# A ninth expert chunk place, an output projection by column halves, and an expert loop written out

## What was changed

The scratch that the program sets aside for dynamic DMA is cut to 512 bytes, and `ring` gets a seventh slot. The slot holds `ada3` in the layer's opening and then is the first place of a ring of nine. Chunk 0 is issued after unit `w7`, chunk 1 after `w11`, ahead of `wo0`. `w_out` is laid out by column halves, the projection's outer loop is over the halves, and `wo0` is used up with tile `wo2_0`. The transposes, logits and squares of the second norm are put in the new order. The expert loop is written out on every engine, and the indices of its slices are constants.

```
-NSLOT = 6
+NSLOT = 7
+SPARE, HIGH, LOW = 6, 7, 8
-        FIXED = {"ada0": 4, "ada2": 5, "ada1": 1, "ada3": 2, "ada11": 3}
+        FIXED = {"ada0": 4, "ada2": 5, "ada1": 2, "ada3": SPARE, "w0": 0, "ada11": 3}
-            last_tile.update(wo0="wo2_1", wo1="wo2_1")
+            last_tile.update(wo0="wo2_0", wo1="wo2_1")
-            PLACE = (4, 7, 6, 5, 1, 2, 0, 3)
+            PLACE = (SPARE, 4, LOW, 5, HIGH, unit_at["wo0"][0], unit_at["wo1"][0], unit_at["ada10"][0], unit_at["ada11"][0])
             RING = len(PLACE)
...
+                def first_chunk(x):
+                    s = PLACE[x]
+                    if s == SPARE:
+                        used_up(sp, "ada3")
...
                     elif name == "w7":
                         prompt_kv()
+                        first_chunk(0)
+                    elif name == "w11":
+                        first_chunk(1)
                 sp.wait_ge(S["out_kv"], base("out_kv") + 64)
-                for x in range(RING - 1):
...
+                for x in range(2, RING - 1):
+                    first_chunk(x)
...
-                for t in range(TT):
-                    for half in range(2):
+                for half in range(2):
+                    landed(pe, f"wo{half}")
+                    wo = slot(f"wo{half}", CH)
+                    for t in range(TT):
                         ps = open_tile(pe, f"wo{t}_{half}")
...
-                            wo = slot(f"wo{k // 4}", D)
-                            ins = nc.tensor.matmul(ps[:, :], MRG[:, k, t * P:(t + 1) * P],
-                                                   wo[:, k % 4, half * CH:(half + 1) * CH], start=(k == 0), stop=(k == KT - 1))
+                            ins = nc.tensor.matmul(ps[:, :], MRG[:, k, t * P:(t + 1) * P], wo[:, k, :],
+                                                   start=(k == 0), stop=(k == KT - 1))
                         close_tile(ins, f"wo{t}_{half}")
+                logits(1, 0)
+                logits(1, 1)
                 logits(2, 0)
-                idle_products(T.at["wo2_0"][0], 1)
...
-                with sp.Fori(0, NE // GRP - 1) as g:
-                    for n in range(GRP * PER):
...
+                for x in range(RING, NE * PER):
+                    used_place_of(x - RING)
+                    fetch(sp, x, chunk(l, x // PER, x % PER))
...
-                with pe.Fori(0, NE // GRP) as g:
+                for g in range(NE // GRP):
...
-    nc = _bacc.Bacc("TRN2", target_bir_lowering=False, num_devices=1)
+    nc = _bacc.Bacc("TRN2", target_bir_lowering=False, num_devices=1, dynamic_dma_scratch_size=512)
```

More of the change, by code:

```diff
@@ L320, in build @@
         land = [sem(f"land{s}") for s in range(NSLOT)]
-        e_land = [sem(f"e_land{s}") for s in range(8)]
+        e_land = [sem(f"e_land{s}") for s in range(9)]
         full = [sem(f"full{b}") for b in range(8)]
@@ L328, in build @@
             x_mixed=6, b_high=32, b_rest=32, br_high=4, br_rest=4, rest_in=16, grow_in=64, sink_in=16, cache_in=64, nab_in=16,
-            nab_ready=1, u_zero=1, sc_ready=3, dve_step=42, route_step=13, conv_step=62, rope_ready=3, scores_done=6,
+            nab_ready=1, u_zero=1, sc_ready=3, dve_step=42, route_step=11, conv_step=62, rope_ready=3, scores_done=6,
             scores_read=6, nmax_ready=6, exps_done=7, p_ready=6, pv0=6, pv1=6, high_act=4, rest_pool=4, high_dve=4,
@@ L332, in build @@
             n2_rs=3, n2_xn=3, wr_in=16, wrm_ready=2, router_max=1, router_exp=1, wk_prompt=2, aff_ready=1, affg_ready=1,
-            cum_ready=1, sel_ready=5, selg_ready=5, e_pair=48, e_down_half=16, silu_done=32, x_done=12, prompt_part=8, op_full=3, op_free=2,
+            cum_ready=1, sel_ready=4, selg_ready=4, e_pair=48, e_down_half=16, silu_done=32, x_done=12, prompt_part=8, op_full=3, op_free=2,
             op_prm=1, op_mod=2, op_gain=1, op_sq=3, op_sd=3, op_rs=3, op_xn=3)
@@ L552, in layer @@
             PER = PAIRS + 2
-            PLACE = (4, 7, 6, 5, 1, 2, 0, 3)
+            PLACE = (SPARE, 4, LOW, 5, HIGH, unit_at["wo0"][0], unit_at["wo1"][0], unit_at["ada10"][0], unit_at["ada11"][0])
+            assert sorted(PLACE) == list(range(9))
             RING = len(PLACE)
@@ L563, in fetch @@
                 s, landing = PLACE[x % RING], e_land[x % RING]
-                if s == 7:
+                if s == LOW:
                     sp.dma_start(low_slot, src[:, 0:3 * D]).then_inc(landing, 16)
@@ L567, in fetch, with chunk_landed @@
                 else:
-                    sp.dma_start(high_slot if s == 6 else ring[:, s, :], src).then_inc(landing, 16)
+                    sp.dma_start(high_slot if s == HIGH else ring[:, s, :], src).then_inc(landing, 16)
             def chunk_row(x, r):
                 s = PLACE[x % RING]
-                if s == 7:
+                if s == LOW:
                     return low_slot[:, r * D:(r + 1) * D] if r < 3 else C[:, FIRST:FIRST + D]
[L575 to L580, removed]
+                return (high_slot if s == HIGH else ring[:, s, :])[:, r * D:(r + 1) * D]
+            def chunk_landed(pe, x):
+                at = x % RING
+                a_layer = len(range(at, NE * PER, RING))
+                pe.wait_ge(e_land[at], (32 if PLACE[at] == LOW else 16) * (l * a_layer + x // RING + 1))
             E = BankTurns()
@@ L822, in prompt_kv @@
                                      src[:, h0 * HD:(h0 + nh) * HD].rearrange("p (h d) -> p h d", d=HD)).then_inc(S["out_kv"], 16)
+                def first_chunk(x):
+                    s = PLACE[x]
+                    if s == SPARE:
+                        used_up(sp, "ada3")
+                    elif s == 4:
+                        copied(sp, f"o{len(ATT) - 1}")
+                    elif s == LOW:
+                        take(sp, parts[-1][0])
+                    elif s == 5:
+                        take(sp, f"p{GATE_ORDER[-1]}_{KT - 1}")
+                    elif s == HIGH:
+                        sp.wait_ge(S["gate_add"], base("gate_add") + 3 * KT)
+                    else:
+                        used_up(sp, latest[s])
+                    fetch(sp, x, chunk(l, x // PER, x % PER))
                 for name, s in units[5:]:
@@ L1115, in mixer_tensor @@
                             ada_small(ADA_AT[idx - 1])
-                landed(pe, "wo0")
-                landed(pe, "wo1")
                 pe.wait_ge(S["gate_add"], base("gate_add") + 3 * KT)
                 def transposed(t, j):
-                    pe.wait_ge(S["x_mixed"], base("x_mixed") + 2 * t + j + 1)
+                    pe.wait_ge(S["x_mixed"], base("x_mixed") + TT * j + t + 1)
                     ps = open_tile(pe, f"y{t}_{j}")
@@ L1159, in mixer_tensor @@
                 between = {(0, 0): [router_bias],
[L1160 to L1164, removed]
-                for t in range(TT):
-                    for half in range(2):
+                           (1, 0): [router_bias_spread, lambda: transposed(0, 0)],
+                           (2, 0): [lambda: transposed(1, 0)],
+                           (0, 1): [lambda: transposed(2, 0)],
+                           (1, 1): [lambda: transposed(0, 1)],
+                           (2, 1): [lambda: transposed(1, 1), lambda: logits(0, 0), lambda: logits(0, 1)]}
+                for half in range(2):
+                    landed(pe, f"wo{half}")
+                    wo = slot(f"wo{half}", CH)
+                    for t in range(TT):
                         ps = open_tile(pe, f"wo{t}_{half}")
@@ L1321, in square_root @@
                     nc.scalar.activation(SD[:, t:t + 1], MS[:, t:t + 1], ACT.Sqrt).then_inc(S["n2_sd"], 1)
+                for t in range(TT):
+                    transposed_copy(t)
                 for t in range(TT - 1):
-                    transposed_copy(t)
                     if t:
                         normalise(t - 1)
-                    act.wait_ge(S["x_mixed"], base("x_mixed") + 2 * t + 2)
+                    act.wait_ge(S["x_mixed"], base("x_mixed") + TT + t + 1)
                     nc.scalar.activation(XN[:, t, :], X[:, t, :], ACT.Square, accum_out=SS[:, t:t + 1]).then_inc(S["n2_sq"], 1)
                     square_root(t)
-                transposed_copy(TT - 1)
                 normalise(TT - 2)
@@ L1333, in mixer_scalar @@
                     cols = slice(half * CH, (half + 1) * CH)
-                    act.wait_ge(S["x_mixed"], base("x_mixed") + 2 * TT - 1 + half)
+                    act.wait_ge(S["x_mixed"], base("x_mixed") + TT * (half + 1))
                     nc.scalar.activation(XN[:, TT - 1, cols], X[:, TT - 1, cols], ACT.Square,
@@ L1563, in mixer_vector @@
                                             ALU.mult).then_inc(S["wrm_ready"], 1)
-                for i, (t, half) in enumerate((t, h) for t in range(TT) for h in range(2)):
+                for i, (t, half) in enumerate((t, h) for h in range(2) for t in range(TT)):
                     ps = take(dve, f"wo{t}_{half}")
@@ L1579, in mixer_vector @@
```

(43 more changed lines are left out.)

## The computation

```
for l in range(2):
    h   = rms_norm(x, norm1_g[l]) * (1 + sc1) + sh1
    z   = h @ w_in[l]                               # 4 mixers + 4 gates of 1024 channels
    x  += g1 * (sum_n sigmoid(gate_n) * (branch_n @ w_branch[l, n])) @ w_out[l]
    h   = rms_norm(x, norm2_g[l]) * (1 + sc2) + sh2
    aff = softmax(h @ w_router[l])                  # 16 experts
    g, idx = top_k(aff.T, cap)                      # 16 prompt and 32 sample tokens each
    for e in range(16):
        y = (silu(h[idx[e]] @ w_e_gate[l, e]) * (h[idx[e]] @ w_e_up[l, e])) @ w_e_down[l, e]
        x[idx[e]] += g2 * g[e] * y
y = rms_norm(x, final_norm_g)
```

## The kernel as it stood

| | before |
|---|---|
| time, median of 3 runs (us) | 1713.14 (1710.33 to 1713.35) |
| span of the profiled execution (us) | 1706.9 |
| PE busy | 1579.2 us, 93% |
| DVE, ACT, POOL busy | 503.5, 489.0, 317.2 us |
| weight and data traffic | 536.29 MB, mean 314 GB/s |
| chain that ended last | PE 69%, DMA 22%, DVE 4%, ACT 3% |

### Profiler output for the unedited kernel

How to read it: one execution, slowest core, us unless ns; L and a number is a source line. 1 busy time by engine, 2 the same in 40 slices (tenths; PEclk the granted TensorE clock), 3 DMA queues, 4 the chain that set the end, 5 groups by cost and what they waited for, 6 DMA issues and landing times.

```text
span 1706.9 us, 20743 instructions
## 1 busy us (share of the span) xinstructions
PE 1579.2 (93%) x8271; PEld 937.4 (55%) x8271; DVE 503.5 (29%) x856; ACT 489.0 (29%) x892; POOL 317.2 (19%) x180
## 2 busy tenths in 40 slices
PE   7999999999999899799899999999999998988986
PEld 4988899944333233243279888997533432432422
DVE  3723444423120121021157334543321211112113
ACT  4335454214112121020153455431321211211211
POOL 1544456400000000000035444552000000000000
PEclk9999999999999999999999999999999999999999
DMA  9624333558999999999994433356499999999995
GB/s 382 229 99 157 149 148 148 202 242 323 425 428 427 428 427 427 428 427 428 424 399 149 141 117 148 148 189 248 184 399 429 426 427 429 426 427 429 427 429 246
DMA packets 52357, 536.29 MB, mean 314 GB/s; under 512 B 13616, under 2 KB 14024, under 8 KB 20296
## 3 DMA queue, kind: packets, MB, share of 16 engines
q1 hardware_dynamic: 52296, 535.43, 76.5%
HBM read 533.05 MB, written 2.36 MB: 314 GB/s over the span
## 4 chain that ended last, share of the span: by engine, by line
PE 69%; DMA 22%; DVE 4%; ACT 3%; issue 1%; SPq 0%; DVEq 0%; ACTq 0%
PE psum L940 22%; PE psum L1719 17%; DMA ring<-in_w_e_down 12%; DMA ring<-in_w_e_gu 9%; PE psum L1748 7%; PE psum L1173 5%; PE psum L1103 3%; PE psum L1687 3%; PE psum L1765 2%; PE psum L697 2%; DMA ring<-in_w_ada 1%; PE psum L1076 1%; PE psum L691 1%; PE psum L1055 1%; ACT WSR L1192 1%
## 5 line engine op out<-in xcount | busy, mean ns | idle before, releaser
L940 PE MATMUL psum<-HTH,WSR 128*128 128x384 f32 x1536 | 412.4, 342 | 2.3 <-ACT arena L620 1.6
L1719 PE MATMUL psum<-ring,arena 128*64 128x512 f32 x1536 | 344.8, 596 | 37.0 <-DMA ring<-in_w_e_gu 35.2
L940 PEld LDWEIGHTS psum<-HTH,WSR 128*128 128x128 f32 x1536 | 279.8, 188 | 16.1 <-issue 12.5
L878 POOL TENSOR_TENSOR WSR<-ring,WSR 128x1024 fp32r<-128x1024 f32 x92 | 223.9, 2433 | 258.0 <-ACT WSR L1192 257.9
L940 PE MATMUL psum<-HTL,WSR 128*128 128x384 f32 x768 | 259.0, 337 | 0.0
L1719 PEld LDWEIGHTS psum<-ring,arena 128*64 128x64 f32 x1536 | 105.3, 137 | 256.1 <-issue 188.4
L1898 DVE TENSOR_TENSOR arena<-arena,psum 64x512 f32<-64x512 f32 x64 | 44.2, 690 | 508.0 <-ACT arena L1802 508.0
L1192 ACT ACTIVATE WSR<-ring 128x1024 fp32r<-128x1024 f32 x96 | 101.6, 1059 | 288.1 <-PE psum L940 286.8
L1748 PE MATMUL psum<-ring,arena 128*64 128x512 f32 x768 | 172.8, 596 | 3.7 <-DMA ring<-in_w_e_down 3.7
L940 PEld LDWEIGHTS psum<-HTL,WSR 128*128 128x128 f32 x768 | 144.3, 188 | 1.0 <-issue 1.0
L1802 ACT ACTIVATE arena<-psum 64x512 f32<-64x512 f32 x64 | 37.6, 588 | 348.0 <-PE psum L1719 347.3
(11 more groups left out here) (218 smaller groups left out, 1620.4 us busy)
## 6 DMA issues: line engine op xcount, KB each, us to landing
ring<-in_w_e_gu SPq DMA_DIRECT2D x96, 2048.0 KB, 28.2
ring<-in_w_e_down SPq DMA_DIRECT2D x48, 2048.0 KB, 31.1
ring<-in_w_ada SPq DMA_DIRECT2D x24, 2048.0 KB, 9.6
ring<-in_w_in SPq DMA_DIRECT2D x22, 2048.0 KB, 8.2
arena<-in_w_e_gu SPq DMA_DIRECT2D x16, 2048.0 KB, 30.4
arena<-in_w_e_gu SPq DMA_DIRECT2D x16, 1536.0 KB, 23.3
arena<-in_w_e_down SPq DMA_DIRECT2D x8, 2048.0 KB, 23.7
arena<-in_w_e_down SPq DMA_DIRECT2D x8, 1536.0 KB, 28.4
```

The costliest lines, as they stand in the source:

```text
L878: nc.gpsimd.tensor_tensor(WSR[:, 1, i % 2], part_src(i), WSR[:, 0, i % 2].bitcast(F32), ALU.subtract).then_inc(S["w_rest"], 1)
L940: ins = nc.tensor.matmul(ps[:, 0:TOK], WSR[:, w, i % 2, k, :], x[:, k, :], start=(k == 0 and w == 0 and x is HTH), stop=(k == KT - 1 and w ...
L1719: ins = nc.tensor.matmul(pb[half][64 * m:64 * m + 64, :], XE[:, k, j, :], w[:, half * CH:(half + 1) * CH], start=(k == 0), stop=(k == KT - 1))
```

## Forecast, written ahead of the run

The prediction took the weight stream at 428 GB/s to bound the expert stages. It summed 1713.1 - 9.8 (ring) + 0 (projection, routing) + 1.5 (loop loads) = 1704.8 us and predicted 1704.5 us, range 1699 to 1710.5.

## Measured

Faster: a run takes 0.69% less time than it did.

The changed kernel takes 1698.56 us (median of 4 runs, 1697.11 to 1701.45) where the kernel before took 1711.74 us (4 runs, 1709.89 to 1713.35) beside it. The ratio is 0.9931, with a 95% interval of 0.9917 to 0.9944: faster by 0.69%, 11.8 us on 1711.7. The profiled spans are 1706.9 us before and 1695.0 us after, 11.9 us apart, so the two traces hold the whole difference.

The account below looks back on a forecast made before the run.

Parts of the forecast that it names:

- the gain is capped by the ring: Expert stages: nine chunks instead of eight are in when the first place comes free, saving 4.9 us a layer, 9.8 in all.
- before the change the ring is full when the first place comes free: Projection to first chunk used up: 20.5 us suffice for the four missing chunks at 4.9 us each, filling the ring of eight.
- the new order of the projection and the tail of the routing are worth 0: Output projection and routing: PE's work stays as it was and the routing's tail about where it was, 0 us.
- the written-out loop costs 1.5 us of instruction loads: Expert loop: added instruction loads take DMA time inside the bound stage, half of the earlier loads' 3 us, so +1.5 us.
- The way that the forecast gave for a slower end: Expert stages: PE stalls at instruction loads beyond its slack, costing 15 us net, about 1718 us; slower was given 0.05.

## Looking back

### Why the prediction was right in its main term and wrong in two others

The change made the kernel 0.69% faster (interval 0.56 to 0.83%), and the main cause is the ninth place of the chunk ring. In the expert stages the weight stream at 427 GB/s is the bound, and it can start no more chunks ahead than there are places. With the last place alone taken out of the changed kernel the ratio to the kernel before went from 0.9931 to 0.9990, 10.1 us, and its two expert stages, read from the use of the first chunk (chunk 0) to the last down product, became 5.2 and 4.8 us longer. One 2 MB chunk takes 4.9 us.

- **Forecast: the gain is capped by the ring, one chunk or 4.9 us a layer.** Right. The stretch from the use of chunk 0 to the last down product went from 440.05 and 438.89 us to 434.95 and 434.62. With chunks 0 and 1 issued at the end of the mixer instead of early the ratio stayed (0.9916, interval 0.9900 to 0.9933) and so did the stages (434.99 and 434.56 us), since the DMA engines had room during the projection anyway.
- **Forecast: before the change the ring is full when the first place comes free.** Nearly. The DMA share was still 0.99 from 400 to 410 us, while with column halves and eight places it was 0.27. The stages of that kernel, 440.17 and 439.42 us, are 1.6 and 1.5 us shorter than those of the kernel before with its loop written out (441.76 and 440.89 us). So bytes brought in ahead had a small worth of their own; whether all of the 1.5 us is that, or the places' new order has a part, no run separates.
- **Forecast: the new order of the projection and the tail of the routing are worth 0.** This is a step that failed. From the projection's start to the use of chunk 0 the kernel needs 68.20 us instead of 70.38, in both layers, because PE's wait of 1.15 us for the residual add and a filler product of 0.89 us, which only keeps PE busy, are gone. The wait could have been read off the trace of before. With the projection put back to token tiles the ratio was 0.9969 instead of 0.9931: the column halves bring 6.5 us, of which the trace of that kernel places 4.4 us ahead of chunk 0 and 1.5 us in the stages.
- **Forecast: the written-out loop costs 1.5 us of instruction loads.** Right in what it blamed, too small in size. Written out alone it made the kernel before 5.1 us slower (1.0030, interval 1.0020 to 1.0040). On SyncE, ACT and DVE alone it cost nothing (1.0003), on PE alone 4.3 us (1.0025). The estimate took half of the 3 us of DMA time that the page of the profile gives to the loads of before. The bytes were foreseen about right, 0.40 MB more on 0.70, but within 400 us of the first stage 0.20 MB of added loads went with 0.54 MB less of weights. That is 1.3 of the 1.71 us by which this stage grew. The loss comes in steps: one chunk arrives 1.7 us late, and the stage does not catch up. Why it is more than the bytes, and the 1.4 us outside the stages, are not explained.

The terms add up. Written out, the loop costs 5.1 us (1.0030). Column halves, two chunks more before the last projection tile, the places' new order and the smaller scratch together, still with eight places, bring 6.8 us (to 0.9990), and the ninth place 10.1 us (to 0.9931): 11.8 us, as measured, against 8.3 forecast. The column halves measured alone, with nine places, are 6.5 of the 6.8, so, within intervals of some 2 us, nothing is left that would need the smaller scratch as a cause; it was not run alone.

The forecast time of 1704.5 us stood on a time before of 1713.1; the ratio on that base gives 1701.3 us, inside the range of 1699.0 to 1710.5, while the changed kernel's own median of 1698.56 us lies half a microsecond under it, in runs where the kernel before took 1711.7. That the sum came closer than its terms is luck: the two errors, -6.5 and +3.6 us, have opposite signs.

The way that the forecast gave for a slower end, PE stalling at each load, is not in the trace. In the middle of the first stage (440 to 840 us) PE is busy for 361.27 us before and 361.16 with PE alone written out, and it waits for weights for 24.6 and 23.7 us.

The Trainium skill, "Runtime: NRT & Kernel Launch", section "Instruction fetch mechanics", says that an engine streams its instructions in 16 KiB blocks through a DMA queue of its own and that crossing a block's boundary is mostly hidden. The changed kernel's trace agrees with the block: 1.10 MB in 67 loads is 16.4 KB each. For PE itself the crossing is hidden here too (361.27 and 361.16 us busy). For the kernel it is not, where the DMA engines are the bound: 4.3 to 5.1 us for 23 blocks more. The same section names the stall at a taken branch whose target is not loaded as one reason why kernels prefer full unrolling. That reason has no support here: three engines without their branches gained nothing (1.0003), and PE with its loop made 2 loads in 400 us where it made 14 written out.

### What to carry to other kernels

Where a weight stream is the bound, count the places that are full at the moment the first one comes free: one more place is worth one transfer per stage, and issuing earlier is worth nothing once the ring fills in time anyway. PE's hardware loop loaded next to nothing once it ran (2 blocks in 400 us); writing it out costs DMA time in just such a stage, so keep that engine's loop if the ring's length lets you, and expect more than the bytes. (A turn of the loop here uses 24 chunks: eight places divide that, nine do not.) When work is reordered "at no cost", list the waits in the old order first: the one that vanishes is part of the sum.

### What the runs showed of the hardware

In a stage that the weight stream fills, instruction loads cost it 2.3 to 2.7 times their bytes. In 400 us the kernel with PE's loop written out had 0.20 MB more of loads and moved 0.46 MB less of weights; with all four engines written out it was 0.54 MB.

The granted TensorE clock can fall to its lower level between the projection and the experts although PE is busy throughout. It did so in layer 2 of the changed kernel with eight places, and in layer 1 of the one with all first chunks issued at the end of the mixer. A window of the former (stretch; length; busy us and instructions of PE, its weight load, DVE, ACT and POOL; granted clock, DMA share, GB/s):

```profile
1227.00:1232.00 5.00, 5.00 (x25) 2.45 (x24) 2.20 (x11) 1.94 (x4) 0.00 (x0) 0.50 0.80 334
```

Its timeline (start, length, engine, line, operation, operands, count) has 16 modulation products there that took 3.62 us:

```profile
1228.99 3.62 PE L700 MATMUL psum<-ring,condT 128*32 128x512 f32 x16
```

In the changed kernel's timeline the same products took 1.93 us at the full clock:

```profile
1223.96 1.93 PE L700 MATMUL psum<-ring,condT 128*32 128x512 f32 x16
```

0.50 of full speed is 1.2 of 2.4 GHz. Just before it fell PE ran 24 router products of 16 columns in a row, which only the new order has. It cost 2.7 and 2.6 us: from the end of the last projection tile, `wo2_1`, to the first expert product it was 19.37 and 19.29 us instead of 16.71. It was seen in 2 of the 6 profiled layers with the projection by column halves and in none of the 10 with token tiles. Whether the filler product that the change took out would have held the clock was not tried.
